# Last two blocks of u and gate by quarters of the tokens, and output weights in the columns they free

### What does this kernel compute?

```python
hn = rmsnorm(x, norm_g)
proj = einsum('btd,de->bte', hn, w_in)          # split into u, v, gate, z, xbc, dt, q, mem_gate
a_out = gelu(u) * (W_s @ layernorm(gelu(v)) + b) * silu(gate)   # per 128-token chunk, 8 channel groups
b_out, ssm_new, conv_new = mamba2_branch(...)   # the samples start from state_ssm, new states go out
c_out = memory_branch(q, mem_gate, mem_k, mem_v)   # the samples' keys and values are caches
y = x + einsum('bte,ed->btd', concat([a_out, b_out, c_out]), w_out)   # 24 channels of 128
y = rmsnorm(y, final_norm_g)
```

### What does the change do?

Blocks u 3 and gate 3 (channels 6 and 7 of each) go by token piece: u 6, u 7, gate 6, gate 7 for one q, then the next q. When gate 7 has read piece q, four output weight channels (two for q = 3) are loaded into that piece's columns of `hnT`, 512 output columns to a row. The first tiles read the weight channels in the order 0 to 5, 10 to 23, 6 to 9. ScalarE and VectorE follow the new order of pieces. Small scratch tiles move from `hn` into other columns, and two of the six half-state buffers move to the columns of `mixT` that the first two tiles have read; their first load waits for those tiles and no longer for the samples' diagonal product.

```diff
+    h0 += [mixf3[:, 0:4, 0:128], mixf3[:, 20:24, 0:128]]
...
+    GATES = [(c, q) for c in range(6) for q in range(5)] + [(c, q) for q in range(5) for c in (6, 7)]
+    W_ORDER = list(range(6)) + list(range(10, 24)) + list(range(6, 10))
...
             if s == 2:
-                sp.wait_ge(*P.at("ss", "py"))
-                sp.wait_ge(*D.at("ss", "xdtE"))
+                sp.wait_ge(*P.at("out", 1, 1))
...
         def load_out(j):
-            if j < 5:
-                po.wait_ge(*finished(*[b for b in BLOCKS if slot_of[b] == j][-1]))
-                dst = ring[:, j * 2048:(j + 1) * 2048]
-            else:
-                po.wait_ge(*P.at("proj", "gate", 7, 4))
-                dst = hn[:, (2 * j - 10) * 1024:(2 * j - 8) * 1024]
...
+        def load_out_rows(q):
+            po.wait_ge(*P.at("proj", "gate", 7, q))
+            for k in range(10 + 4 * q, min(14 + 4 * q, 24)):
+                r = (k - 10) % 4
+                e.dma_start(out=hnT[:, 2 * r:2 * r + 2, q * 512:(q + 1) * 512], in_=w_out[k * 128:(k + 1) * 128, :].rearrange("p (h c) -> p h c", h=2)).then_inc(*W.mark("rows%d" % k, k))
...
-            if s == 14:
-                load_out(0)
-                load_out(1)
-        for j in range(2, 12):
-            load_out(j)
+            if s == 13:
+                for j in range(3):
+                    load_out(j)
+            if s >= 14:
+                load_out_rows(s - 14)
+        for q in (2, 3):
+            load_out_rows(q)
+        load_out(3)
+        load_out(4)
...
-        for n in range(4):
+        for n in range(3):
...
+        for q in range(5):
+            project("u", 6, q, SEVEN)
+            project("u", 7, q, SEVEN)
+            if q < 4:
+                sample_keys(12 + q)
+            project("gate", 6, q, SEVEN)
+            project("gate", 7, q, SEVEN)
+            if q < 4:
+                sample_scores(12 + q)
+            if q > 0:
+                mixed(6, q - 1)
+                mixed(7, q - 1)
+        mixed(6, 4)
+        mixed(7, 4)
...
-            for k in range(k0, k1):
-                pe.wait_ge(*W.at("out%d" % (k // 2), k // 2))
+            for n in range(k0, k1):
+                k = W_ORDER[n]
+                pe.wait_ge(*(W.at("out%d" % (k // 2), k // 2) if k < 10 else W.at("rows%d" % k, k)))
```

More of the change, by code:

```diff
@@ L238, in build @@
     Vb = [alloc(2048, BF16).rearrange("p (m e) -> p m e", m=2) for i in range(2)]
-    xs_at = top[0]
     xs_s = alloc(1024, BF16); sxE = alloc(1024, BF16); srh = alloc(256); decP = alloc(128); h0b = alloc(1024, BF16); h0T = alloc(1024, BF16)
-    h0 = [alloc(512) for i in range(4)] + [arf[:, xs_at // 4:xs_at // 4 + 512], hn[:, 15360:16384].bitcast(F32)]
+    h0 = [alloc(512).rearrange("p (a n) -> p a n", a=4) for i in range(4)]
     bvv = alloc(2048, BF16).rearrange("p (i c) -> p i c", i=8)
     us2 = alloc(64); srs = [alloc(64) for i in range(2)]
-    junk = hn[:, 14336:15360]; sG = hn[:, 15360:16384]; scb = hn[:, 16384:16512]; bmS = hn[:, 16512:16768]
+    bmS = alloc(256, BF16)
+    junk = hnT[:, 4:6, 1536:2048]; sG = [hnT[:, 6 + g, 1536:2048] for g in range(2)]; scb = hnT[:, 0:2, SMP:TT]
     pS = h0T.rearrange("p (a m) -> p a m", a=4)[:, 0:2, :]
     mixf3 = mixf.rearrange("p (c t) -> p c t", c=24)
+    h0 += [mixf3[:, 0:4, 0:128], mixf3[:, 20:24, 0:128]]
     sy, seR = mixf3[:, 4:12, 0:64], mixf3[:, 12:20, 0:64]
@@ L487, in load_state @@
             if s == 2:
-                sp.wait_ge(*P.at("ss", "py"))
-                sp.wait_ge(*D.at("ss", "xdtE"))
+                sp.wait_ge(*P.at("out", 1, 1))
             if s >= 3:
                 sp.wait_ge(*O.at("st%d" % k, s - 3, half))
-            e.dma_start(out=h0[k].rearrange("p (a n) -> p a n", a=4), in_=st_ssm[s, 4 * half:4 * half + 4].rearrange("a p n -> p a n")).then_inc(*H.mark("h0_%d" % k, s, half))
+            e.dma_start(out=h0[k], in_=st_ssm[s, 4 * half:4 * half + 4].rearrange("a p n -> p a n")).then_inc(*H.mark("h0_%d" % k, s, half))
         def store_state(s, half):
@@ L496, in store_state @@
             sp.wait_ge(*D.at("st", s, "new", half))
-            e.dma_start(out=o_ssm_s[s, 4 * half:4 * half + 4].rearrange("a p n -> p a n"), in_=h0[k].rearrange("p (a n) -> p a n", a=4)).then_inc(*O.mark("st%d" % k, s, half))
+            e.dma_start(out=o_ssm_s[s, 4 * half:4 * half + 4].rearrange("a p n -> p a n"), in_=h0[k]).then_inc(*O.mark("st%d" % k, s, half))
         for i in range(3):
@@ L607, in load_out @@
         def load_out(j):
-            if j < 5:
-                po.wait_ge(*finished(*[b for b in BLOCKS if slot_of[b] == j][-1]))
-                dst = ring[:, j * 2048:(j + 1) * 2048]
-            else:
-                po.wait_ge(*P.at("proj", "gate", 7, 4))
-                dst = hn[:, (2 * j - 10) * 1024:(2 * j - 8) * 1024]
-            e.dma_start(out=dst.rearrange("p (k c) -> p k c", k=2), in_=w_out[j * 256:(j + 1) * 256, :].rearrange("(k p) c -> p k c", p=128)).then_inc(*W.mark("out%d" % j, j))
+            po.wait_ge(*finished(*[b for b in BLOCKS if slot_of[b] == j][-1]))
+            e.dma_start(out=ring[:, j * 2048:(j + 1) * 2048].rearrange("p (k c) -> p k c", k=2),
+                        in_=w_out[j * 256:(j + 1) * 256, :].rearrange("(k p) c -> p k c", p=128)).then_inc(*W.mark("out%d" % j, j))
+        def load_out_rows(q):
[3 more added lines that the diff above has]
+                e.dma_start(out=hnT[:, 2 * r:2 * r + 2, q * 512:(q + 1) * 512], in_=w_out[k * 128:(k + 1) * 128, :].rearrange("p (h c) -> p h c", h=2)).then_inc(*W.mark("rows%d" % k, k))
         for s in range(16):
@@ L650, in pool_program @@
                     po.wait_ge(*A.at("st", s, "h0b", half))
-                    h3 = h0[(2 * s + half) % 6].rearrange("p (a n) -> p a n", a=4)
+                    h3 = h0[(2 * s + half) % 6]
                     e.tensor_tensor(h3, h3, decP[:, s * 8 + half * 4:s * 8 + half * 4 + 4].unsqueeze(2).to_broadcast([128, 4, 128]), ALU.mult).then_inc(*G.mark("st", s, half))
@@ L1042, in tensor_program, with wout @@
                 mixed(2 * n + cc, 4)
-        def wout(k):
+        for q in range(5):
[12 more added lines that the diff above has]
+        mixed(7, 4)
+        def wout(k, half):
             if k < 10:
-                return ring[:, (k // 2) * 2048 + (k % 2) * 1024:(k // 2) * 2048 + (k % 2) * 1024 + 1024]
-            return hn[:, (k - 10) * 1024:(k - 9) * 1024]
+                return ring[:, (k // 2) * 2048 + (k % 2) * 1024 + half * 512:(k // 2) * 2048 + (k % 2) * 1024 + half * 512 + 512]
+            q, r = (k - 10) // 4, (k - 10) % 4
+            return hnT[:, 2 * r + half, q * 512:(q + 1) * 512]
         def mixed_ready(i):
@@ L1071, in first_tiles @@
                         bs[i, half] = take(PROJ, ("out", i, half), (D, ("out", i, "res", half)))
-            for k in range(k0, k1):
-                pe.wait_ge(*W.at("out%d" % (k // 2), k // 2))
+            for n in range(k0, k1):
+                k = W_ORDER[n]
+                pe.wait_ge(*(W.at("out%d" % (k // 2), k // 2) if k < 10 else W.at("rows%d" % k, k)))
                 for i in range(2):
                     for half in range(2):
-                        ins = e.matmul(bank(bs[i, half]), mixT[:, k, i * 128:(i + 1) * 128], wout(k)[:, half * 512:(half + 1) * 512], start=k == 0, stop=k == 23)
-                        if k == 23:
+                        ins = e.matmul(bank(bs[i, half]), mixT[:, k, i * 128:(i + 1) * 128], wout(k, half), start=n == 0, stop=n == 23)
+                        if n == 23:
                             ins.then_inc(*P.mark("out", i, half))
@@ L1084, in half_tile @@
             for k in range(24):
-                ins = e.matmul(bank(b)[:L], mixT[:, k, i * 128:i * 128 + L], wout(k)[:, half * 512:(half + 1) * 512], start=k == 0, stop=k == 23)
+                ins = e.matmul(bank(b)[:L], mixT[:, k, i * 128:i * 128 + L], wout(k, half), start=k == 0, stop=k == 23)
             ins.then_inc(*P.mark("out", i, half))
@@ L1156, in sample_diag @@
                     h = 2 * c + hh
-                    ins = e.matmul(o[hh * 64:(hh + 1) * 64, :], xs_s[0:64, h * 64:(h + 1) * 64], sG[0:64, h * 64:(h + 1) * 64], start=False, stop=True, skip_group_check=True)
+                    ins = e.matmul(o[hh * 64:(hh + 1) * 64, :], xs_s[0:64, h * 64:(h + 1) * 64], sG[h // 8][0:64, (h % 8) * 64:(h % 8 + 1) * 64], start=False, stop=True, skip_group_check=True)
             ins.then_inc(*P.mark("ss", "py"))
@@ L1572, in gate_u @@
             u = ua[:, j % 2, lo:lo + n]
-            e.tensor_tensor(u, u, sg[(5 * j + q) % 3][:, 0:n], ALU.mult).then_inc(*D.mark("gmlp", j, q, "ug"))
+            e.tensor_tensor(u, u, sg[GATES.index((j, q)) % 3][:, 0:n], ALU.mult).then_inc(*D.mark("gmlp", j, q, "ug"))
         def mixed(j, q):
@@ L1581, in mixed @@
             if k >= 2:
-                dv.wait_ge(*D.at("gmlp", (k - 2) // 5, (k - 2) % 5, "out"))
+                dv.wait_ge(*D.at("gmlp", *GATES[k - 2], "out"))
             L = 128 if q < 4 else 4
@@ L1608, in vector_program @@
```

(35 more changed lines are left out.)

### What does the profiler show before the change?

The page is one execution under the profiler, slowest core; times in us unless marked ns, Lnnn a source line. Parts: engine busy times, 40 slices in busy tenths (PEclk is TensorE's granted clock), DMA queues, the critical chain, the costliest instruction groups (busy, mean ns, idle before and its releaser), DMA issues.

```text
span 1111.6 us, 18583 instructions; the slowest of 8 cores (1096.9 to 1111.6 us)
## 1 busy us (share of the span) xinstructions
PE 932.2 (84%) x6589; PEld 490.4 (44%) x6696; DVE 569.3 (51%) x968; ACT 532.2 (48%) x876; POOL 150.9 (14%) x177
## 2 busy tenths in 40 slices
PE   1798997978898778988776799699998599897997
PEld 1344454455454334444443344355555245453543
DVE  3589995146565444545557576254336233342342
ACT  3477775365465565756566523255554032322211
POOL 5000010001001000000000023211012023323300
PEclk9989998988999689998887799899999899998999
DMA  9931208229410110303010102876456969999842
GB/s 177 183 81 58 68 1 95 31 44 149 56 20 4 17 20 1 38 2 38 1 20 1 39 20 38 104 99 82 69 82 104 194 157 224 219 211 240 223 124 67
DMA packets 99671, 94.52 MB, mean 85 GB/s; under 512 B 6002, under 2 KB 80018, under 8 KB 99580
## 3 DMA queue, kind: packets, MB, share of 16 engines
q0 software_dynamic: 52928, 43.10, 30.7%
q1 hardware_dynamic: 46652, 50.22, 15.3%
HBM read 116.16 MB, written 20.24 MB: 123 GB/s over the span
## 4 chain that ended last, share of the span: by engine, by line
PE 53%; DMA 13%; DVE 11%; ACT 10%; issue 9%; SPq 1%; POOL 1%; DVEq 0%; ACTq 0%; POOLq 0%
PE pp L715 23%; PE pp L1085 9%; PE pp L983 5%; DMA hn<-w_out 4%; DMA o_ssm_s<-ar 3%; DVE mix L1283 3%; DMA mix<-x_p 3%; PE pp L842 2%; DMA ar<-st_ssm 2%; PE pp L838 2%; ACT ar L1942 1%; DMA o_ssm_s<-hn 1%; ACT ar L1890 1%; PE pp L1009 1%; PE pp L916 1%
## 5 line engine op out<-in xcount | busy, mean ns | idle before, releaser
L715 PE MATMUL pp<-hn,ring 128*128 128x512 bf16 (+1 forms) x1710 | 354.0, 358 | 16.9 <-ACT mix L1815 7.8
L715 PEld LDWEIGHTS pp<-hn,ring 128*128 128x128 bf16 x1760 | 154.2, 100 | 187.4 <-issue 38.5
L1283 DVE SCALAR_TENSOR_TENSOR mix<-pp,ar,mix 128x509 f32<-128x509 f32 (+1 forms) x144 | 97.5, 742 | 20.3 <-ACT mix L1759 19.9
L1085 PE MATMUL pp<-hn,mix 128*128 128x512 bf16 (+1 forms) x413 | 96.0, 382 | 0.4
L566 POOL TENSOR_TENSOR ar<-ar 128x1 f32<-128x1 f32 (+1 forms) x53 | 39.7, 750 | 383.6 <-DVE ar L1623 145.8
L1616 DVE TENSOR_TENSOR ar<-pp,ar 128x512 f32<-128x512 f32 (+1 forms) x34 | 23.2, 690 | 123.0 <-PE pp L1085 112.5
L1085 PE MATMUL pp<-ring,mix 128*128 128x512 bf16 (+1 forms) x281 | 70.7, 395 | 2.3 <-DVE ar L1616 0.8
L559 POOL DMA_DIRECT2D ring<-w_in x27 | 24.4, 908 | 325.5 <-PE pp L715 248.8
L1085 PEld LDWEIGHTS pp<-hn,mix 128*128 128x128 bf16 (+1 forms) x420 | 41.8, 100 | 50.5 <-issue 2.2
L983 PE MATMUL pp<-ring,hn 128*128 128x512 bf16 (+1 forms) x272 | 59.9, 380 | 0.5 <-ACT mix L1964 0.5
L2036 ACT ACTIVATE hn<-ar 128x1024 bf16<-128x1024 f32 (+1 forms) x17 | 17.9, 1055 | 68.1 <-DVE ar L1616 68.0
(11 more groups left out here) (303 smaller groups left out, 1632.4 us busy)
## 6 DMA issues: line engine op xcount, KB each, us to landing
ring<-w_in POOLq DMA_DIRECT2D x27, 512.0 KB, 9.7
mix<-x_p SPq DMA_DIRECT2D x16, 512.0 KB, 6.8
ar<-ck POOLq DMA_DIRECT2D x16, 512.0 KB, 6.9
ar<-x_p SPq DMA_DIRECT2D x16, 512.0 KB, 8.7
ar<-cv POOLq DMA_DIRECT2D x16, 512.0 KB, 9.9
y_p<-ar SPq DMA_DIRECT2D x16, 512.0 KB, 5.6
ar<-st_ssm SPq DMA_DIRECT2D x27, 256.0 KB, 6.5
o_ssm_s<-ar SPq DMA_DIRECT2D x27, 256.0 KB, 7.6
```

The source lines that it names most:

```text
L715: ins = e.matmul(bank(b)[:, 0:n], w[:, k, (c % 2) * 128:(c % 2) * 128 + 128], hnT[:, k, lo:lo + n], start=k == 0, stop=k == 7)
L1085: ins = e.matmul(bank(b)[:L], mixT[:, k, i * 128:i * 128 + L], wout(k)[:, half * 512:(half + 1) * 512], start=k == 0, stop=k == 23)
L1283: e.scalar_tensor_tensor(to, row[:, 0:509 + kk] if q == 0 else row[:, kk:kk + 509], cwc[:, c, 1 + kk:2 + kk], to, ALU.mult, ALU.add).then_ ...
```

### What were the times without the change?

| What | Value |
|---|---|
| median of three executions | 1107.0 us (1104.24 to 1107.97) |
| the profiled execution | 1113.1 us |
| its span, slowest core (core 4) | 1111.6 us |
| TensorE busy | 932.2 us (84%) |
| VectorE, ScalarE busy | 569.3 us, 532.2 us |
| chain that ended last | TensorE 53%, DMA 13%, DVE 11%, ACT 10%, issue 9% |
| of it, DMA into `hn` from `w_out` | 4% |

### What was expected?

Where the change acts, the kernel was taken to wait for weights. Nearly all of 22 us could go; less about 3, 4 and 1 us, that leaves 14 us: 1093 us, 8 times in 10 between 1086 and 1101.

### What happened to the run time?

New time over old: 0.9923, so faster.

The changed kernel took 1099.97 us as a median of 20 executions, the kernel before 1109.5 us in the same series; the ratio is 0.9923 with a 95% interval of 0.9907 to 0.9939, which is 8.5 us less on the 1107.0 of before. In some executions of either kernel the cores of one die run longer at a lower granted clock; ratios and means over executions leave those executions out. In the profiled execution the slowest core's span is 1101.7 us (it was 1111.6), and the mean of the eight spans 1091.5 us (it was 1103.1; over the 18 executions of the change that count it is 1092.4). The difference of these two profiled executions, 11.6 us, is larger than that of the medians; single spans scatter by some 5 us from execution to execution, so the ratio counts.

The account below looks back on a forecast made before the run.

Parts of the forecast that it names:

- Nearly all of the 22 us could go: Stretch 850 to 897 us, first two output tiles: 47 us less about 25 us of work, the rest nearly all removable.
- 25 us of work: First output tiles' stretch: four half tiles at full clock, 21.4 us, plus some 4 us for the sample's small products.
- What I took off: Deductions from the 22 us: about 3 us at the start, about 4 us for the triangle, about 1 us for late weights.
- The later start: Ahead of the first tiles: about 3 us more, from four queued DVE mixes instead of two and four banks taken at once.
- The 4 us for the small triangle: First tiles' stretch: about 4 us deducted for c_utri_s, still loaded after the last mix and three residual loads.
- 1 us for late weights: First output tiles: about 1 us deducted for weights that still come late.
- The tail should only shift: Behind 897 us: DMA at 0.83 and more with the same states and values to move, so no change in length.
- ScalarE's more frequent changes of function: Last projections: ACT, busy 20.08 of 36 us before 850, was said to have room; its alternation holding banks was the slower risk.
- the way to a slower kernel that I named: Projections lose some 17 us as weights delay the last sample keys and ACT's alternation holds banks: 1110 us; slower, chance 0.04.

### Why was the prediction right in its cause and too large in its size?

The cause was right: the weights. Before, TensorE came to the first two output tiles while 14 of 24 weight channels were only being requested, waited 11.9 us for them as a mean of eight cores, and worked at a granted clock of 0.84 as a mean in these tiles. With the change the channels load during the last projections, in which the bytes moved rose from 99 to 173 GB/s while TensorE stayed full, and TensorE's wait for weights is zero on all cores. The two tiles' matmuls went from 40.0 to 25.6 us. Of these 14.4 us, 11.9 are the wait, and 3.6 the work, which took 28.0 us before and 24.4 after, at a clock of 0.92; a new wait of 1.1 us for VectorE goes off. When the weights alone were requested late again and all else kept, the tiles took 44.7 us and the mean of the cores' spans rose from 1092.4 to 1107.9 us, above the 1099.6 of the kernel before in that series. That shows the main cause. The time was forecast at 1093 us, 14 us less; measured were 8.5 us less (ratio 0.9923), inside the range, at its slower side.

- **"Nearly all of the 22 us could go" was the step that failed.** It took the stretch from the last projections to the half tile behind the first two output tiles, 47 us on the slowest core, less 25 us of work, and gave the whole difference, 22 us, to the weights. But 3.9 us of it stood ahead of the first tiles and 1.8 us behind them, and had nothing to do with weights; I took off only what would be added to them. And the slowest core had the longest stretch of the eight, 48.0 us against a mean of 45.7. The tiles alone could give 40.0 less 25 us, 15 us, and gave 14.4. What I took off was too large as well, 8 us against 5.6 measured, and that hid a part of the error.
- **The later start was sized rightly, 3 us forecast and 2.7 measured.** The first tiles take four banks at once, and VectorE has four full mixes to do, 1.46 us each, behind the last large gate products. With two of these put ahead of the last gate products the start came only 0.2 us earlier, as VectorE had no gap left. That their number sets the start is read from the rows, and from the kernel before, which has two there; no run of the change had fewer.
- **The 4 us for the small triangle, a 16 KB constant that VectorE needs for the samples, were in the right place with half the wrong reason.** Behind the tiles 2.0 us were lost in a longer wait for the residual and 0.9 us in a slower half tile, 2.9 us in all. Loading the triangle first made the tiles 1.8 us shorter but left the residual's wait at 3.0 us. VectorE's order held it: 8 us of work between TensorE's row products for the samples and the residuals, of which 2.28 us were masks needed later. With the masks moved behind the residuals the wait fell to 0.9 us. TensorE's wait for weights had hidden this: with the weights late again the wait for the residual was 0.8 us, as before the change.
- **1 us for late weights:** none was seen.
- **"The tail should only shift" held.** The part behind the stretch took 194.9 us before and 192.3 after, within the scatter of cores. Nor did it take back a further gain: with the triangle loaded first and the masks moved as well, the stretch shrank by another 4.6 us in the profiled execution, and the mean span over three executions by 4.7, to 1087.7 us.
- **ScalarE's more frequent changes of function** and the weights on the keys' queue, the way to a slower kernel that I named, cost the projections 0.1 us of 122.5. But one change of function, 1.28 us, stands in the chain of waits ahead of the first tiles, so a part of the 2.7 us there can be ScalarE's; no run tells how much.

The sum of the means: 14.4 less in the tiles, 2.7 more ahead, 2.0 more behind, 0.9 more in the half tile, 8.8 us in all; the ratio gives 8.5.

### What carries over to other kernels?

Before a stretch's idle time is given to one cause, take off the waits at its two ends that stand there for other reasons, and read the stretch on all cores, not on the slowest. When a transfer's wait goes, look at what the other engines do in their fixed order during it: work that the wait had hidden comes onto the path, here 8 us of VectorE ahead of a residual. Buffers that are freed piece by piece, by ordering the last reader by pieces, are worth it where the transfers have room for the load, here a DMA share of 0.64 in the last block.

### What did the runs show of the hardware?

The same wait was followed by different clocks. After 3.2 us of waiting for the residual, core 4 of the kernel after ran the half tile at a granted clock of 0.64, while core 0, after the same 3.2 us, ran it at 1.00. The busy time by stretch of the two:

```profile
888.36:896.50 8.14, 8.14 (x26) 3.00 (x27) 1.89 (x3) 3.32 (x8) 0.56 (x1) 0.64 0.30 93
```

```profile
881.30:886.60 5.30, 5.21 (x24) 2.38 (x25) 1.93 (x3) 3.36 (x8) 0.56 (x1) 1.00 0.25 99
```

So a wait of this size cost nothing more on one core and nearly 3 us more on another. Of the six cores that waited 3.0 to 3.2 us two ran the half tile at the full clock and four did not. The Trainium skill, "TensorE: Matmul & The Clock Gate", section "What's actually happening", says that the clock has two levels, 1.2 GHz after idleness and 2.4 GHz after sustained work. The two rows agree with that, the 0.64 being a mixture of the two: on core 4 the granted clock is 0.50 over the first 3.00 us of the half tile and 1.00 over its last 1.50.

A 16 KB load took 13.8 to 17.3 us to land, by core, behind three residuals and a gain of 512 KB each on the same queue, and still 4.9 to 7.4 us when it was the first. The Trainium skill, "DMA: Bandwidth & Descriptors", section "Queues, rings and completion order", says that each DMA engine consumes descriptors in ring order, though a later one may finish its write before an earlier one. The longer landing behind the large loads agrees with the order; what the 4.9 to 7.4 us consist of was not taken apart.
